# Four fused transformer layers on one core: the last two layers' transposes moved into their projection and their banded attention

**Profile.** One profiled execution on the slowest core, in us unless ns is written; L12 is line 12 of the kernel. 1 busy time (PEld: TensorE's weight loads), 2 busy tenths in 40 slices (PEclk: granted clock), 3 DMA queues, 4 the chain that ended last, 5 costly groups with the idle time before them and its releaser, 6 DMA issues.

```text
span 2566.9 us, 30991 instructions
## 1 busy us (share of the span) xinstructions
PE 2460.0 (96%) x12524; PEld 2008.3 (78%) x12524; DVE 1488.2 (58%) x2116; ACT 932.3 (36%) x1424; POOL 210.7 (8%) x141
## 2 busy tenths in 40 slices
PE   7989999999998999999998889999999888999999
PEld 6767888888876788888886668888888666888887
DVE  5867543435586754343558676646465876655544
ACT  4464422223336432222343543222234364322222
POOL 2001200000200120000132002000012201100000
PEclk9989999999998999999999899999999999999999
DMA  4100222222220022222322002222232200322222
GB/s 177 67 34 1 83 99 99 99 99 99 99 83 18 1 84 97 99 99 99 107 90 99 2 1 94 90 96 98 99 115 99 82 2 3 109 98 89 98 98 99
DMA packets 30238, 205.32 MB, mean 80 GB/s; under 512 B 3344, under 2 KB 3728, under 8 KB 6032
## 3 DMA queue, kind: packets, MB, share of 16 engines
q1 hardware_dynamic: 30096, 203.35, 22.5%
HBM read 201.24 MB, written 2.10 MB: 79 GB/s over the span
## 4 chain that ended last, share of the span: by engine, by line
PE 88%; DVE 7%; DVEq 2%; ACT 2%; issue 1%; DMA 0%; POOL 0%; ACTq 0%; SPq 0%
PE bank L1449 25%; PE bank L1451 25%; PE bank L1450 25%; PE bank L1599 2%; PE bank L1575 2%; PE bank L1556 2%; PE bank L1531 1%; DVE a_conv L969 1%; PE bank L1794 1%; PE bank L1742 1%; DVE w_lo L713 1%; DVE b_p L1324 1%; PE bank L1586 1%; PE bank L1909 1%; DVE neg_max L1312 1%
## 5 line engine op out<-in xcount | busy, mean ns | idle before, releaser
L713 DVE TENSOR_TENSOR w_lo<-w_raw,w_hi 128x2048 fp32r<-128x2048 f32 (+1 forms) x190 | 433.9, 2284 | 415.5 <-ACT w_hi L318 415.4
L1449 PE MATMUL bank<-h_ffn_hi,w_hi 128*128 128x512 f32 x1408 | 548.6, 390 | 0.0
L1451 PE MATMUL bank<-h_ffn_hi,w_lo 128*128 128x512 f32 x1408 | 547.8, 389 | 0.0
L1450 PE MATMUL bank<-h_ffn_lo,w_hi 128*128 128x512 f32 x1408 | 547.7, 389 | 0.0
L318 ACT ACTIVATE w_hi<-w_raw 128x2048 fp32r<-128x2048 f32 (+1 forms) x190 | 360.0, 1895 | 506.2 <-PE bank L1451 457.4
L1451 PEld LDWEIGHTS bank<-h_ffn_hi,w_lo 128*128 128x128 f32 x1408 | 264.3, 188 | 54.9
L1450 PEld LDWEIGHTS bank<-h_ffn_lo,w_hi 128*128 128x128 f32 x1408 | 264.3, 188 | 54.7
L1449 PEld LDWEIGHTS bank<-h_ffn_hi,w_hi 128*128 128x128 f32 x1408 | 264.3, 188 | 54.6
L1449 PE MATMUL bank<-act_hi,w_hi 128*128 128x512 f32 x704 | 273.9, 389 | 0.0
L1450 PE MATMUL bank<-act_lo,w_hi 128*128 128x512 f32 x704 | 273.9, 389 | 0.0
L1451 PE MATMUL bank<-act_hi,w_lo 128*128 128x512 f32 x704 | 273.9, 389 | 0.0
(11 more groups left out here) (296 smaller groups left out, 3448.8 us busy)
## 6 DMA issues: line engine op xcount, KB each, us to landing
w_raw<-weights SPq DMA_DIRECT2D x188, 1024.0 KB, 4.7
residual<-x_in SPq DMA_DIRECT2D x8, 256.0 KB, 6.1
x_out<-residual SPq DMA_DIRECT2D x8, 256.0 KB, 2.0
cst<-consts SPq DMA_DIRECT2D x1, 960.0 KB, 10.5
par_b<-params_b SPq DMA_DIRECT2D x1, 627.0 KB, 11.5
par_a<-params_a SPq DMA_DIRECT2D x1, 244.0 KB, 2.7
w_raw<-weights SPq DMA_DIRECT2D x2, 64.0 KB, 1.9
```

The lines of the kernel that those rows point to most:

```text
L713: nc.vector.tensor_tensor(w_lo[s][:, cols], w_raw[s][:, cols], w_hi[s][:, cols].bitcast(F32), ALU.subtract).then_inc(w_ready, 1)
L1449: mm(out, ahi, bhi, start=start, stop=False)
L1450: mm(out, ahi, blo, start=False, stop=False)
L1451: return mm(out, alo, bhi, start=False, stop=stop)
```

**Timings so far.**

| what | value |
|---|---|
| median of 3 runs (lowest, highest) | 2561.71 us (2561.38, 2570.74) |
| profiled execution | 2568.79 us |
| its span, first to last instruction | 2566.9 us |
| PE busy, share of the span | 2460.0 us, 96% |
| DVE busy | 1488.2 us, 58% |
| ACT busy | 932.3 us, 36% |
| POOL busy | 210.7 us, 8% |
| mean granted TensorE clock, share of 2.4 GHz | 0.979 |

**Computes.**

```python
h = rmsnorm(x, g_attn[l])
proj = jnp.einsum('bsd,dc->bsc', h, w_in[l])
qa, ka, va, qb, kb, vb = jnp.split(proj, offs, axis=-1)
qa = apply_rope(rmsnorm(qa.reshape(B, S, SWA_Q_HEADS, HEAD_DIM), qn_a[l]), cos_a, sin_a)
...
ya = windowed_gqa_sink(qa, ka, va, sink[l])
...
yb = diff_attention(qb, kb, vb, lam)
yb = rmsnorm(yb, subln[l]) * (1.0 - lambda_init)
y = jnp.concatenate([ya.reshape(B, S, SWA_Q), yb.reshape(B, S, DIFF_V)], axis=-1)
x = x + jnp.einsum('bsm,md->bsd', y, w_out[l])
...
```

**Modification.** Four things move in layers 2 and 3; the arithmetic is the same.

1. The two turns of ka and the four of qa go into the last pair of projection groups (vb): ka's behind its first half, qa's behind its third. They use banks 5, 6, 7, 4, 5, 6.
2. The eight turns of qb and kb go into the banded attention, ahead of the scores of steps 1, 2, 3, 4, 6, 7, 8 and 10 (`TURN_STEPS`), all eight into bank 3. ACT takes the high part at the end of the same step, behind the second exponential; DVE takes the low part behind its copy. The keys of the banded attention get tiles of their own (`b_kd_hi`, `b_kd_lo`).
3. The splits of the first two groups of the output projection (groups 9 and 10 of the layer) go from the projection into steps 12 and 14 of the banded attention; the residual scaling of layer 2 goes from the projection to steps 7 to 14; the rope tables are made a little later.
4. In the differential attention the squares and their sums go from DVE (one multiplication, one reduction of 128 x 512) to ACT (four squares of 128 x 128 with accumulation), and DVE's remaining small step comes one step later.

```diff
@@ ACT, layers 2 and 3
+                def turned_hi(m):
+                    hi = B["b_kd_hi"][:, m, :] if m < 2 else h_mix_hi[:, m - 2, :] if m < 10 else B["b_kt_hi"][:, m - 10, :]
+                    tile_hi(m, tb, hi)
...
                 for m in range(6):
-                    tile_hi(m, tb, B["b_kt_hi"][:, m, :])
-                for m in range(8):
-                    tile_hi(6 + m, tb, h_mix_hi[:, m, :])
+                    turned_hi(m)
+                for half in range(2):
+                    evict_pair(g0 + 7, half, lambda t: B["b_vb"][:, t, :])
...
                 for i in range(20):
...
+                    if i in (12, 14):
+                        split_hi(g0 + 3 + i // 2)
                     if i < 16:
                         pair_exp(lay, i, 0, window(i // 4)[1] * P, probs)
...
                         factors_copy(lay, (i - 5) // 4, B["b_r"])
+                    if i in TURN_STEPS:
+                        turned_hi(6 + TURN_STEPS.index(i))
...
+                def diff_squares(t):
+
+                    act.wait_ge(do_free, 4 * l + t + 1)
+                    for h in range(4):
+                        nc.scalar.activation(sq[0][:, h * P:(h + 1) * P], B["b_dm"][:, t, h * P:(h + 1) * P], ACT.Square,
+                                             accum_out=ssq[:, t, h:h + 1])
+                    act.drain().then_inc(dsq_done, 1)
@@ DVE, layers 2 and 3
                 if l == 0:
                     norm_bc(2 * lay)
-                    for k in range(KT):
-                        nc.vector.scalar_tensor_tensor(residual[:, k, :], residual[:, k, :], par_a[:, 0, A_FIN + k:A_FIN + k + 1],
-                                                       rstd_bc[:, :], ALU.mult, ALU.mult)
-                split_lo(g0 + 3)
                 split_lo(g0 + 4)
...
                 rope_b(1, 3)
+                for m in range(2):
+                    turned_lo(m)
                 rope_b(2, 0)
-                split_lo(g0 + 9)
                 rope_b(2, 1)
+                for m in range(2, 6):
+                    turned_lo(m)
                 rope_b(2, 2)
-                split_lo(g0 + 10)
                 rope_b(2, 3)
...
                         pair_copy(lay, i - 2, window((i - 2) // 4)[1] * P, pts)
+                    if i in TURN_STEPS:
+                        turned_lo(6 + TURN_STEPS.index(i))
+                    if i in (12, 14):
+                        split_lo(g0 + 3 + i // 2)
+                    if l == 0 and 7 <= i < 7 + KT:
+                        k = i - 7
+                        nc.vector.scalar_tensor_tensor(residual[:, k, :], residual[:, k, :], par_a[:, 0, A_FIN + k:A_FIN + k + 1],
+                                                       rstd_bc[:, :], ALU.mult, ALU.mult)
...
-                    nc.vector.tensor_tensor(sq[0][:, :], dst, dst, ALU.mult)
-                    dve.drain()
+                def diff_var(t):
+
+                    dve.wait_ge(dsq_done, 4 * l + t + 1)
                     cols = ssq[:, t, 0:4]
-                    nc.vector.tensor_reduce(cols, sq[0][:, :].rearrange("p (h d) -> p h d", d=P), AX.X, ALU.add)
-                    dve.drain()
                     nc.vector.tensor_scalar(cols, cols, 1.0 / P, EPS, ALU.mult, ALU.add).then_inc(gn_var, 1)
@@ PE, layers 2 and 3
             def turn(count, base, src):
 
-                if count >= 2:
-                    pe.wait_ge(t_free, base + count - 1)
+                j = turn_bank(base, count)
+                earlier = [n for n in range(count) if turn_bank(base, n) == j]
+                if earlier:
+                    pe.wait_ge(t_free, base + earlier[-1] + 1)
...
-                pe.wait_ge(rope_ready, 8 + 12 * l + 12)
...
+                def turn_first_key():
+                    pe.wait_ge(r_taken, 4 * lay + 1)
+                    pe.wait_ge(rope_ready, ropes + 12)
+                    turn_diff(4)
+
+                def turn_last_key():
+                    pe.wait_ge(r_taken, 4 * lay + 2)
+                    turn_diff(7)
+
+                def queries_taken():
+                    pe.wait_ge(t_free, base + 10)
+
+                def keys_taken():
+                    pe.wait_ge(t_free, base + 13)
...
+                               {0: keys_turned, 1: second_scores, 2: third_scores, 3: lambda: turn_diff(2), 4: lambda: turn_diff(3),
+                                5: queries_taken, 6: turn_first_key, 7: lambda: turn_diff(5), 8: lambda: turn_diff(6), 9: keys_taken,
+                                10: turn_last_key, 13: last_key_taken})
...
+TURN_STEPS = (1, 2, 3, 4, 6, 7, 8, 10)
+def turn_bank(base, count):
+    return (5, 6)[count % 2] if base < 20 else TURN_B[count]
+TURN_B = (5, 6, 7, 4, 5, 6) + (3,) * 8 + (5, 6, 5, 6)
```

More of the change, by code:

```diff
@@ L396, in tile_hi @@
                 kw = {} if scale is None else {"scale": scale}
-                nc.scalar.activation(dst, bank[5 + count % 2][:, :], ACT.Identity, **kw).then_inc(t_hi_done, 1)
+                nc.scalar.activation(dst, bank[turn_bank(base, count)][:, :], ACT.Identity, **kw).then_inc(t_hi_done, 1)
             def pair_exp(lay, i, par_, width, probs):
@@ L827, in tile_lo @@
                 dve.wait_ge(t_hi_done, base + count + 1)
-                src = bank[5 + count % 2][:, :]
+                src = bank[turn_bank(base, count)][:, :]
                 if scale is None:
@@ L1358, in _ @@
                             norm_diff(t - 1)
+                    if i >= 8 and i % 4 == 0 and i < 20:
+                        diff_var((i - 8) // 4)
+                diff_var(3)
                 norm_diff(3)
@@ L1526, in turn @@
             def turn(count, base, src):
[L1528 to L1529 removed]
+                j = turn_bank(base, count)
+                earlier = [n for n in range(count) if turn_bank(base, n) == j]
+                if earlier:
+                    pe.wait_ge(t_free, base + earlier[-1] + 1)
                 for t in range(TB):
[L1531 removed]
+                    last = nc.tensor.transpose(bank[j][:, t * P:(t + 1) * P], src(t), ident)
                 last.then_inc(t_done, 1)
@@ L1856, in _ @@
                 token_half(g0 + 2, 1)
-                for g in range(g0 + 3, g0 + IN_B, 2):
+                base = 20 + 18 * l
+                ropes = 8 + 12 * l
+                for g in (g0 + 3, g0 + 5):
                     token_pair(g)
-                base = 20 + 18 * l
-                pe.wait_ge(rope_ready, 8 + 12 * l + 12)
-                turns = ([(B["b_kdup"], m * HD) for m in range(2)]
-                         + [(B[n], m * P) for n in ("b_kb", "b_qa", "b_qb") for m in range(4)])
@@ L1863, in _ @@
-                for n, (src, at) in enumerate(turns):
-                    turn(n, base, lambda t: src[:, t, at:at + P])
-                for j in range(4):
-                    open_bank(j, g0 + IN_B)
-                pe.wait_ge(t_free, base + 14)
-                pe.wait_ge(qk_raw, 12 + 10 * (l + 1))
-                kt_hi, kt_lo = B["b_kt_hi"], B["b_kt_lo"]
-                pair_attention(lay, True, lambda j: (h_mix_hi[:, j, :], h_mix_lo[:, j, :]),
-                               lambda m: (kt_hi[:, m, :], kt_lo[:, m, :]),
-                               lambda g, b: B["b_va"][:, b, g * HD:(g + 1) * HD], True,
-                               pair_tiles(B, "b_p"), pair_tiles(B, "b_pt"), {})
+                for second in range(2):
+                    enter(g0 + 7 + second)
+                    pair_half(g0 + 7, second, 0)
+                    if second == 0:
+                        pe.wait_ge(rope_ready, ropes + 4)
+                        for m in range(2):
+                            turn(m, base, lambda t: B["b_kdup"][:, t, m * HD:m * HD + P])
+                    else:
+                        for m in range(4):
+                            turn(2 + m, base, lambda t: B["b_qa"][:, t, m * P:(m + 1) * P])
+                    pair_half(g0 + 7, second, 1)
@@ new lines, in keys_turned, with second_scores, third_scores, turn_diff @@
+                def keys_turned():
+                    pe.wait_ge(qk_raw, 12 + 10 * l + 4)
+                    pe.wait_ge(t_free, base + 6)
+                def second_scores():
+                    for j in (0, 1, 3):
+                        open_bank(j, g0 + IN_B)
+                    pe.wait_ge(rope_ready, ropes + 8)
+                    turn_diff(0)
+                def third_scores():
+                    open_bank(2, g0 + IN_B)
+                    turn_diff(1)
+                def turn_diff(n):
+                    m = n % 4
+                    src = B[("b_qb", "b_kb")[n // 4]]
+                    turn(6 + n, base, lambda t: src[:, t, m * P:(m + 1) * P])
@@ L1884, in _ @@
                                 rows = slice(c * HD, (c + 1) * HD)
-                                last = mm(bank[DS_BANKS[i % 2][c]][:, :], qt[rows, 4 + h, ts_], kt[rows, 2 + h, :],
+                                last = mm(bank[DS_BANKS[i % 2][c]][:, :], qt[rows, 4 + h, ts_], kt[rows, h, :],
```

56 lines of the change are left out of this document (33 added, 23 removed).

**After the run.** The kernel now needs 0.65% more time.

The changed kernel takes 2581.37 us (median of six runs, 2580.61 to 2584.60), the kernel before beside it 2565.05 us (six runs, 2561.38 to 2570.74). The ratio is 1.0065, with a 95% interval of 1.0053 to 1.0077: 17 us slower, between 14 and 20. The forecast was 2581.7 us and 20.0 us slower.

What follows compares the result with a forecast made beforehand. PE was taken to carry most of the chain, with waits for DVE and ACT. Terms -41.6 + 46.2 + 7.6 + 16.2 - 8.4 gave +20.0 us on a median of 2561.71: forecast 2581.7, range 2556 to about 2602.

Steps and rivals of the forecast that it cites:

- start of the banded attention: Layers 2 and 3: first row maxima come right at the end of the ropes, gaining 41.6 us.
- eight turns in bank 3: Banded attention up to step 10: one bank makes each step's chain serial, costing 23.1 us a layer, 46.2 in all.
- the clock: PE's turns and scores in the serial steps: lower clock costs nothing to 15.1 us; half taken, 7.6.
- splits and scaling: Banded attention, steps 7 to 14: splits cost 6.4 us a layer, scaling 3.4 in layer 2, together 16.2.
- differential attention: Squares moved from DVE to ACT: 1.4 us gained for three blocks in each of two layers, 8.4 in all.
- hidden hand-over: Rival, steps 2 to 10: tiles free before PE's next turn, only turn time paid, kernel faster at 2539 us; chance 0.17.
- The slow clock throughout: Rival, banded attention: all eighteen hand-overs at 1.2 GHz, 27.5 us slower, 2589 us; chance 0.12.
- at best -9.2: Differential attention: the most that moving the squares to ACT was to give, 9.2 us.

Runs made afterwards that it cites:

- the two runs on the hand-over: Changed kernel with ACT's high part ahead of the exponentials: with DVE's low part also moved right behind the maxima, 2547.46 us; with ACT's alone moved, 2553.10 us.
- the fastest kernel: Changed kernel with eight turns in a row ahead of the banded attention over four banks, qb's early, scaling early, splits in quarters: 2518.38 us.

**Why the prediction was right, point by point.**

The direction, the mechanism and the total were right; two terms were not, and their errors largely cancelled. That the median, 2581.37 us, lies 0.3 from the forecast's 2581.7 is luck besides: the kernel before came out 3.3 us higher than the 2561.71 that the forecast started from, and the change cost some 3 us less than forecast.

| step of the prediction | forecast | measured |
|---|---|---|
| start of the banded attention | -41.6 | -43.0 (23.5 + 19.5) |
| eight turns in bank 3, with the clock | +46.2 + 7.6 | +55.5 (6.5 + 49.0) |
| splits and scaling in steps 7 to 14 | +16.2 | +22.1 |
| differential attention | -8.4 | -17.5 (12.3 + 5.2) |
| sum | +20.0 | +17.1 |

- **The start.** Right to 0.8 and 0.6 us in the two layers. The ropes' end was what the new start hangs on, and PE's wait of 2.71 us is gone.
- **The eight turns in bank 3.** Right in kind and in size: 3.1 us per hand-over, where 3.0 was forecast, and the two runs on the hand-over moved it in both links. The point from which the *hidden hand-over* decides, 1.9 us, was put to the test as well: with ACT and DVE reordered a hand-over costs (10.3 + 10.1 + 2 x 2.3) / 18 = 1.4 us, and that kernel is faster than the one before.
- **The clock.** At full clock the serial steps were to cost 46.2 us; they cost 55.5, so 9.3 of the 15.1 that were left open, more than the half that was taken. That this is the clock can be added up. Over the eighteen hand-overs the turns and the stretches from the scores' start to the maxima took 8.5 us more than at full clock (0.63 and 0.82 in the forecast; 1.05 for scores with three key blocks, as in step 8 of the changed kernel, at a granted 1.00). The other 0.8 is that these steps took 21.2 us before in layer 3, and not layer 2's 22.0. The granted clock was 0.76 and 0.67 in steps 2 to 10. The slow clock throughout did not come: of the 14 turns from step 2 on, in both layers, seven took 0.66 us, five 1.09 to 1.11, and two lay between.
- **Splits and scaling.** The two splits cost 6.35 and 6.12 us a layer, against 6.4. But the forecast had 3.2 for each, and against the kernel with the splits back the one of step 12 cost 1.2 and 1.6 us, the one of step 14 5.1 and 4.5; that the sum came out is luck. The scaling cost 2.2, against 3.4. What the step left out is 3.7 us a layer more behind step 10. The sum ended the serial chain at step 10, "nine hand-overs a layer", as if steps 11 to 15 then ran as before. They did not: without any split steps 11 and 12 still took 4.1 to 4.8 us instead of 2.5 to 2.6. What holds them stays open.
- **Differential attention.** This is the step that failed in size: "-1.4 x 3 x 2" counted DVE's own time for three blocks, and the measured gain is twice that. Of the six blocks, three gained 1.8 us each: the first of either layer (scores 9 to 10: 4.77 and 4.78 to 2.99) and the third of layer 3 (behind the last scores). There the granted clock was 1.00 before as well, and the gain is a little over DVE's 1.54. The other three gained 3.1 (scores 13 to 14: 6.65 to 3.59, in both layers) and 3.4 (behind the last scores in layer 2). There PE had done its transposes and products behind the wait partly at the lower clock (a granted 0.75 and 0.72 in scores 13 to 14, 1.00 after). The step priced a DVE operation on the path by its duration and left this out; the bound "at best -9.2" was for that reason no bound. The six make 14.9 us; most of the rest, 1.9, lies in steps 2 to 5, ahead of the first block, and is not the squares'. Whether ACT's squares cost nothing, as forecast, cannot be read off: an exponential starts right behind them without another wait (1503.19 and 1513.66 in layer 2), and yet every block gained more than DVE's 1.54.

The range and the sign would have held without the cancellation: with the right figure for the squares and the rest as forecast the sum is +10.9, which is still slower, but inside what a measurement can tell from no change.

**What to carry to other kernels.**

When work moves into a loop through a single buffer, write down that buffer's round trip in the order of each engine's list: here the place of one ACT instruction, behind two exponentials instead of ahead of them, was worth 10 to 13 us a layer. Price work on the path by the wait that it gives PE plus what PE may then do at the lower clock, not by its own duration alone: here the second part came with half of the blocks. Long operations that hide on average (a split of 2.3 us between two maxima) do not hide in one step; in quarters, spread over more steps, they nearly did.

**What the runs showed of the hardware.**

- A wait of 2.94 us on PE was followed by 2.65 us at a granted 0.53, where the same matmuls at 1.00, behind a wait of 1.15 us, took 1.48. For that block a microsecond taken from DVE gave back nearly two; over all blocks the squares, 1.54 us on DVE, were worth 15.7 us (on the kernel before) and 19.3 (on the changed one) for six. But a wait of 2.64 us was followed by a granted 0.56 in layer 2 and by 1.00 in layer 3: the length of one wait does not tell which comes.
- The fall does not come at once: in the changed kernel a turn behind a wait of 3.20 us took 0.66 us, as at full clock, and the scores right behind it fell (0.52 and 0.53 for pairs that take 0.34 at full clock, six of transposes 1.49 instead of 0.82).
- In the fastest kernel 16 transposes in a row, behind a wait of 1.51 us, took 1.94 us at a granted 1.00. The sentence of the Trainium skill that the prediction weighed (TensorE: Matmul & The Clock Gate, Part 4: PE-mode transpose) would have them at the lower clock; here, as in the earlier trace rows, they are not. In the turns of layer 2 before, where PE did nothing but transposes behind its wait of 8.75 us, the first eight took 1.97 us at a granted 0.50 and the eight at 1413.88 took 1.25 at 1.00, so the full clock also came back during transposes alone.
